# One set of squares for two chained RMS norms, and the residual normalised inside the next matmul pass

## The chip, the cores and the metric

The kernel runs on one core of a Trainium2 chip. The metric is the device time of one execution in microseconds (us), taken as the median of several runs. Besides those runs one execution was profiled.

## What is computed

Two blocks follow one another on 16 meta tokens and 256 sequence tokens with a model width of 1024. What matters here is the joint between them:

```python
    h = h + peer_ffn(rmsnorm(h, norm_ffn_w[l]), ...)
    return rmsnorm(h, norm_final_w)[:, N_META:]     # end of the first block, eps 1e-5
...
    # second block: its own 16 meta tokens stand in front of the 256 rows
    h = jnp.concatenate([meta_tokens_2, x], axis=1)
    h = h + 0.5 * _swiglu(_rms_norm(h, ln_ffn1[0]), ffn1_wi[0], ffn1_wo[0])   # eps 1e-6
```

Here rmsnorm(x, w) is x / sqrt(mean(x*x) + eps) * w over the width. So at the joint the residual h is normalised once with norm_final_w (the result is the new residual), and that result is normalised again with ln_ffn1 before it enters the first matmul of a gated feed-forward layer of width 2816.

## The kernel before, in words

Activations lie transposed: h is a tile of 128 partitions by 8 blocks (k = 0 to 7) of 128 features by T = 272 token columns, the first 16 of them (META) the meta tokens. Weights stream from memory through a ring of four slots of 128x1024 float32, one slot being one unit. SyncE (SP) issues the load of a unit when the matmuls of the unit four before it are done (semaphore unit_done). To multiply nearly in float32 with fast passes, each operand is split into a rounded high part and a low remainder: ScalarE (ACT) writes the unit's high part to w_hi (part_high, L420), VectorE (DVE) the remainder to ring_lo (part_low, L426), and TensorE (PE) does three matmuls for each block (split, L533 to L535): high by high, low by high, high by low. The activations are split alike into hw_hi and hw_lo.

The joint stands after the loop up, the last stage of the expert layer of the first block. Its order on the engines, written out by hand, is:

- PE: the last up unit (L834), 16 transposes of the layer's output (L852), then stats("final") (L546): eight float32 matmuls with a constant matrix of 1/1024 give the mean of squares of h, in PSUM bank 4.
- DVE: the remainders of units 0 and 1 of ffn1_in (queued in the tail of up), two copies (L1618), eight additions of the transposed output to h (L1621), the reciprocal of the root (invert, L1207), eight multiplications that write the normalised residual h (L1626), and then gain eight times: hw_hi = h * ln_ffn1 (L1213) and hw_lo = h * ln_ffn1 - hw_hi (L1214).
- ACT: squares of each block of h (L1926), the root (L1931), squares of each block of the normalised h, and the high part of unit 2.
- GpSimd (POOL): adds the eight blocks of squares into one (L2367), writes some small constants (L2386 to L2395), and later adds a mask to sixteen tiles of attention bias (L2400), one for each pair of feed-forward units.
- SP: when the transposes are done, loads the mask and 3.3 MB of attention bias (L488 to L492), and then the ring's units 4 and on of ffn1_in (L444).

The second norm's factor is not needed before the matmuls: ffn1_in multiplies h * ln_ffn1 unnormalised, and every result column is multiplied with rstd when DVE takes it out of PSUM (L1645). Only unit 0 waits block by block for hw_lo (normed_before); after it comes one matmul over the summed squares (summed_stats, L552), then root and reciprocal. In ffn1_in DVE does for each unit: take the result out (L1645), write the remainder of the unit after next (L426), and for each second unit multiply the two halves of the gate and split the product (L1653, L1657, L1659). This runs as group(it), of four units each: group 0 written out, groups 1 to 10 in a loop.

Of the kernel before, what the change touches and what calls it, by code (L numbers as in the profile page):

```python
# [14 lines left out]
P = 128  # L15
# [106 lines left out]
def build(nc, a, out):  # L122
# [3 lines left out]
    with ExitStack() as ctx:  # L126
# [102 lines left out]

        SUMMED = {n: i for i, n in enumerate(["peer", "ffn1", "a", "ffn2", "ffn3", "b", "ffn4"])}  # L230
        NORM = {n: i for i, n in enumerate(["mix", "peer", "final", "ffn1", "a", "ffn2", "ffn3", "b", "ffn4"])}

# [277 lines left out]
        def _(pe):  # L510
# [29 lines left out]

            def stats(norm, c0, matrix="mean_d"):

                n = NORM[norm]
                for k in range(KD):
                    pe.wait_ge(sq_ready, 8 * n + k + 1)
                    last = nc.tensor.matmul(ps[:, 4, c0:T], C(matrix), sq[:, k, c0:T], start=k == 0, stop=k == KD - 1)  # L546
                last.then_inc(stat_ready, 1)

            def summed_stats(norm, c0):
# [15 lines left out]
            def loop_8(name, parts, n, norm=None, c0=0):  # L565

                u0, o0 = SPLIT0[name], OUT0[name]
                pe.wait_ge(acc_free, o0)
                if norm:
                    for s in range(RING):  # L570
                        pe.wait_ge(acc_free, o0 + s - 3)
                        split(u0 + s + 1, s, acc_bank(s, n), *parts, normed_before=8 * (NORM[norm] - 1) if s == 0 else None)
# [275 lines left out]
            for j in range(KD):  # L848
# [5 lines left out]
                last.then_inc(y_acc, 1)  # L854
            pe.wait_ge(h_ready, 2)
            stats("final", META)


# [114 lines left out]
            for e in range(16):  # L973
                straight("a_in", e, normed(0), T, normed_before=None if e else 8 * (NORM["a"] - 1))
# [74 lines left out]
            for e in range(5):  # L1049
                straight("b_in", e, normed(0), T, normed_before=None if e else 8 * (NORM["b"] - 1))  # L1050
# [144 lines left out]
        def _(dve):  # L1195
# [411 lines left out]
            with dve.Fori(0, UNITS["up"] // RING - 1) as it:  # L1607
                for s in range(RING):
                    low("up", s + 2, it)
                    hidden_low(it, s + 2)  # L1610
            for s in range(UNITS["up"] - RING, UNITS["up"]):
                low("up", s + 2)
# [4 lines left out]
            for half in range(2):  # L1617
                V_.tensor_copy(y_tok[:, 1, half * 512:(half + 1) * 512], ps[:, 2 + half, :]).then_inc(y_tok_ready, 1)  # L1618
            for j in range(KD):
# [4 lines left out]
            dve.wait_ge(meta_loaded, 16)  # L1624
# [4 lines left out]
            dve.wait_ge(h_ready, 16)  # L1629
            for k in range(KD):  # L1630
                gain(VEC["ln_ffn1"], k, 0)


            def ffn(f, c0, base):
# [6 lines left out]
                def group(it, first):  # L1641
                    for s in range(RING):
# [19 lines left out]
                group(0, True)  # L1662
                with dve.Fori(1, FF_CHUNKS // 2) as it:
                    group(it, False)
                add_three(f"ffn{f}_out", base, c0)

# [253 lines left out]
        def _(act):  # L1920
# [175 lines left out]
            for half in range(2):  # L2096
                A_(y_tok[:, 0, half * 512:(half + 1) * 512], ps[:, half, :], ACT.Copy).then_inc(y_tok_half, 1)
            squares("final", META, h_ready, 0)
            root("final", META, EPS_1)
            squares("ffn1", 0, h_ready, 8)  # L2100

            def ffn(f, c0):
                high(f"ffn{f}_in", 2)
                root(f"ffn{f}", c0, EPS_2)
                o0 = OUT0[f"ffn{f}_in"]
# [222 lines left out]
        def _(pool):  # L2330
# [53 lines left out]

            sum_squares("ffn1", 0)
            nc.gpsimd.memset(pair_mean[:, :], 0.0)  # L2386
# [109 lines left out]
```

## Time and profile before

| What | Value |
|---|---|
| Median of 3 runs | 2374.51 us (2373.65 to 2376.01) |
| The profiled execution's own time | 2369.07 us |
| Its span on the core | 2367.3 us |
| Mean granted clock of PE | 0.973 of full speed |
| PE busy, share of the span | 2241.8 us, 95% |
| DVE busy | 1634.0 us, 69% |
| ACT busy | 1159.0 us, 49% |
| POOL busy | 268.5 us, 11% |

Times of instructions count from the start of the span. An engine's busy time leaves out waits. The granted clock is the share of TensorE's full clock that the chip let through: 1.00 is 2.4 GHz and 0.50 is 1.2 GHz. A float32 matmul call shows as two MATMUL records.

### The profile page before, as it was taken

To read this page: it belongs to the slowest core of one execution; us is meant where nothing else is said; L and a number is where in the kernel's file an instruction comes from. 1 tells how busy PE (TensorE), PEld (TensorE's weight loads), DVE (VectorE), ACT (ScalarE), POOL (GpSimd) and SP (SyncE) were. 2 spreads that over 40 slices of the span, in tenths; PEclk is the share of its full clock that TensorE was granted. 3 is DMA by queue.
4 is the path that set the end of the run, shared out by engine and by line. 5 is a ranking of instruction groups with operands and counts; after the bars stand their busy time and mean duration, and the time that the engine had idled before them with its cause. 6 is when DMAs were issued, how large, how long until landed. Compare 5 with 4: busy or idle time off the path is not lost.

```text
span 2367.3 us, 43157 instructions
## 1 busy us (share of the span) xinstructions
PE 2241.8 (95%) x15584; PEld 2053.9 (87%) x15584; DVE 1634.0 (69%) x2950; ACT 1159.0 (49%) x1661; POOL 268.5 (11%) x177
## 2 busy tenths in 40 slices
PE   6988999999997899999989999999999999999999
PEld 5977799999996788888789998789999999558999
DVE  6699668999948855555687664666667666366764
ACT  4433237777777655555534443533444444444443
POOL 3652010000005400000021010010010000201000
PEclk8998999999998999999989999889999999999999
DMA  3432365566563166666655553135565555203555
GB/s 127 147 110 67 113 187 170 185 186 186 183 183 116 40 190 188 187 187 190 192 166 170 178 174 118 54 108 176 170 186 176 170 181 165 72 18 111 184 185 178
DMA packets 107970, 359.48 MB, mean 152 GB/s; under 512 B 12992, under 2 KB 21568, under 8 KB 107760
## 3 DMA queue, kind: packets, MB, share of 16 engines
q1 hardware_dynamic: 105792, 354.04, 48.4%
q10 hardware_dynamic: 2096, 4.36, 0.5%
q8 instruction: 50, 0.82, 0.1%
q14 instruction: 32, 0.26, 0.0%
HBM read 356.22 MB, written 6.46 MB: 153 GB/s over the span
## 4 chain that ended last, share of the span: by engine, by line
PE 85%; DVE 9%; issue 2%; ACT 2%; DMA 1%; POOL 1%; SPq 0%; DVEq 0%; ACTq 0%; POOLq 0%
PE ps L533 20%; PE ps L535 19%; PE ps L534 19%; PE ps L834 15%; DVE ps L1338 2%; PE ps L1075 1%; DVE hot_keys L1575 1%; PE ps L759 1%; PE ps L1150 1%; PE ps L1109 1%; PE ps L813 1%; DVE ring_lo L426 0%; PE ps L1126 0%; DVE big L1882 0%; ACT w_hi L420 0%
## 5 line engine op out<-in xcount | busy, mean ns | idle before, releaser
L533 PE MATMUL ps<-hw_hi,w_hi 128*128 128x272 f32 (+1 forms) x3112 | 901.2, 290 | 34.0 <-DVE hw_lo L1214 11.4
L535 PE MATMUL ps<-hw_hi,ring_lo 128*128 128x272 f32 (+1 forms) x3112 | 894.2, 287 | 0.0
L534 PE MATMUL ps<-hw_lo,w_hi 128*128 128x272 f32 (+1 forms) x3112 | 892.9, 287 | 0.0
L420 ACT ACTIVATE w_hi<-ring 128x1024 fp32r<-128x1024 f32 x629 | 664.4, 1058 | 448.7 <-DMA ring<-in_ffn_in_dram 142.9
L426 DVE TENSOR_TENSOR ring_lo<-ring,w_hi 128x1024 fp32r<-128x1024 f32 x589 | 732.4, 1244 | 219.6 <-ACT w_hi L420 215.7
L533 PEld LDWEIGHTS ps<-hw_hi,w_hi 128*128 128x128 f32 x3112 | 594.3, 191 | 48.1 <-issue 27.4
L535 PEld LDWEIGHTS ps<-hw_hi,ring_lo 128*128 128x128 f32 x3112 | 594.3, 191 | 0.0
L534 PEld LDWEIGHTS ps<-hw_lo,w_hi 128*128 128x128 f32 x3112 | 593.1, 191 | 0.4
L834 PE MATMUL ps<-w_hi,hid_parts 128*128 128x512 f32 x1024 | 279.7, 395 | 2.3 <-DVE hid_parts L1602 2.3
L834 PEld LDWEIGHTS ps<-w_hi,hid_parts 128*128 128x128 f32 x1024 | 192.8, 188 | 47.5 <-issue 2.5
L533 PE MATMUL ps<-gated_hi,w_hi 128*128 128x272 f32 (+1 forms) x704 | 201.7, 287 | 3.6 <-DVE big L1645 3.6
L535 PE MATMUL ps<-gated_hi,ring_lo 128*128 128x272 f32 (+1 forms) x704 | 201.2, 286 | 0.0
L534 PE MATMUL ps<-gated_lo,w_hi 128*128 128x272 f32 (+1 forms) x704 | 200.8, 285 | 0.0
L2367 POOL TENSOR_TENSOR sq<-sq 128x272 f32<-128x272 f32 (+1 forms) x49 | 55.0, 1123 | 1235.6 <-ACT sq L2128 479.2
L834 PE MATMUL ps<-ring_lo,hid_parts 128*128 128x512 f32 x512 | 160.5, 395 | 0.0
L1645 DVE TENSOR_TENSOR big<-ps,rstd 128x272 f32<-128x272 f32 (+1 forms) x176 | 77.0, 437 | 113.7 <-PE ps L535 108.6
L533 PEld LDWEIGHTS ps<-gated_hi,w_hi 128*128 128x128 f32 x704 | 132.4, 188 | 4.5 <-issue 4.5
L534 PEld LDWEIGHTS ps<-gated_lo,w_hi 128*128 128x128 f32 x704 | 132.5, 188 | 0.0
L535 PEld LDWEIGHTS ps<-gated_hi,ring_lo 128*128 128x128 f32 x704 | 132.3, 188 | 0.0
L2065 ACT ACTIVATE hid_parts<-big 128x256 fp32r (+1 forms) x128 | 53.4, 418 | 130.3 <-PE ps L834 126.7
L834 PEld LDWEIGHTS ps<-ring_lo,hid_parts 128*128 128x128 f32 x512 | 96.5, 188 | 22.5
L2375 POOL TENSOR_TENSOR diff<-con,slot_t 128x1024 f32<-128x1024 f32 x32 | 64.6, 2023 | 441.1 <-DVE slot_t L1553 420.0
(387 smaller groups left out, 2474.9 us busy)
## 6 DMA issues: line engine op xcount, KB each, us to landing
ring<-in_ffn_in_dram SPq DMA_DIRECT2D x176, 512.0 KB, 3.5
ring<-in_down_dram SPq DMA_DIRECT2D x128, 512.0 KB, 3.5
ring<-in_up_dram SPq DMA_DIRECT2D x128, 512.0 KB, 3.5
ring<-in_ffn_out_dram SPq DMA_DIRECT2D x96, 512.0 KB, 3.5
ring<-in_a_in_dram SPq DMA_DIRECT2D x24, 512.0 KB, 3.5
ring<-in_xbc_dram SPq DMA_DIRECT2D x16, 512.0 KB, 3.6
ring<-in_conf_dram SPq DMA_DIRECT2D x16, 512.0 KB, 3.5
ring<-in_mix_out_dram SPq DMA_DIRECT2D x16, 512.0 KB, 3.5
```

The source lines that it names most:

```text
L420: nc.scalar.activation(w_hi[:, u % RING, :], ring[:, u % RING, :], ACT.Copy).then_inc(hi_done, 1)
L426: eng.tensor_tensor(ring_lo[:, u % RING, :], ring[:, u % RING, :], w_hi[:, u % RING, :].bitcast(F32), ALU.subtract).then_inc(split_done, 1)
L533: nc.tensor.matmul(bank_out, w_hi[:, b, w], hi(k0 + k), start=start and k == 0, stop=False)
L534: nc.tensor.matmul(bank_out, w_hi[:, b, w], lo(k0 + k), start=False, stop=False)
L535: last = nc.tensor.matmul(bank_out, ring_lo[:, b, w], hi(k0 + k), start=False, stop=stop and k == m - 1)
L759: last = nc.tensor.matmul(ps[:, (0, 1, 2, 5)[j % 4], (j // 4) * SEQ:(j // 4 + 1) * SEQ], ring[:, u % RING, k * P:(k + 1) * P], mix[:, KD * ...
L834: last = nc.tensor.matmul(ps[:, 2 * t + half, :], hid_parts[:, part, t * P:(t + 1) * P], weight[:, s, half * 512:(half + 1) * 512], start= ...
L1338: relay(V_.scalar_tensor_tensor(sums[k % 2], x, V("conf_w", j * CONF_TAPS + k), sums[k % 2], ALU.mult, ALU.add), k == CONF_TAPS - 1)
L1645: V_.tensor_tensor((up_a, up_b)[s % 2][:, p, c0:T], ps[:, s, 0:T - c0], rstd[:, c0:T], ALU.mult).then_inc(acc_free, 1)
L2065: A_(hid_parts[:, c % PARTS, :], at(hid, it * 4 + c), ACT.Copy).then_inc(hid_hi_done, 1)
L2367: nc.gpsimd.tensor_tensor(sq[:, 0, c0:T], sq[:, 0, c0:T], sq[:, k, c0:T], ALU.add).then_inc(sq_sum, 1)
L2375: nc.gpsimd.tensor_tensor(diff[:, b, :, :], bc(C("iota"), 1, 8), bc(keys, 2, P), ALU.subtract).then_inc(hot_diff, 1)
```

## The change

Both norms are now made from one set of squares. With r the factor of the first norm, the mean of squares of the second is r*r times the mean of norm_final*norm_final*h*h; the two factors together come to one root, of the mean of (norm_final squared + 1e-6) * h*h, plus 1e-11. So the raw sum h, times the product of both gains (gain_1), is what ffn1_in multiplies, and the eviction of ffn1_in applies one joint factor.

- In the tail of the up loop DVE makes gain_1, the weights weight_1, a constant, the meta columns of hw_hi and hw_lo, and the squares of the meta columns: eight small instructions. ACT loads the table of Sqrt there, with one instruction of a single column.
- Each block of h is, after its addition, scaled into hw_hi by ACT (a copy with a scale per partition), squared by ACT, and DVE writes hw_lo two blocks behind the additions.
- PE first does eight matmuls over the meta squares (16 columns), then runs unit 0 block by block, and from block 4 on puts between the blocks two float32 matmuls for each block of squares: one with 1/1024, for the final norm alone (bank 5), and one with weight_1 spread over 128 columns (bank 4). The sums of blocks 4 to 7 follow after unit 0.
- ACT takes three roots in place of two. DVE takes the reciprocal of the joint root as before. The residual itself is normalised later: in groups 1 and 2 of ffn1_in, written out for this, DVE takes one more reciprocal (256 columns) and multiplies one block of h in each of the eight units.
- POOL no longer sums squares for this norm. The order on SP is unchanged.

```diff
+            def ffn1_first(u0, bank_out, hi, lo):
+                n = 8 * NORM["ffn1"]
+                def final_sums(k):
+                    if k == 0:
+                        pe.wait_ge(h_ready, 4)
+                    pe.wait_ge(sq_ready, n + k + 1)
+                    nc.tensor.matmul(ps[:, 5, 0:SEQ], C("mean_d"), sq[:, k, META:T], start=k == 0, stop=k == KD - 1)
+                    return nc.tensor.matmul(ps[:, 4, META:T], weight_1[:, k:k + 1].broadcast_to([P, P]), sq[:, k, META:T],
+                                            start=k == 0, stop=k == KD - 1)
+                pe.wait_ge(h_ready, 2)
+                for k in range(KD):
+                    nc.tensor.matmul(ps[:, 4, 0:META], C("mean_d"), meta_sq[:, k, :], start=k == 0, stop=k == KD - 1)
+                pe.wait_ge(split_done, u0 + 1)
+                for k in range(KD):
+                    pe.wait_ge(hw_ready, n + k + 1)
...
+                    if k >= 4:
+                        final_sums(k - 4)
+                for k in range(4, KD):
+                    last = final_sums(k)
+                last.then_inc(stat_ready, 1)
...
+            dve.wait_ge(meta_loaded, 16)
+            link(V_.tensor_tensor(gain_1, nf, g1, ALU.mult))
+            link(V_.scalar_tensor_tensor(weight_1, nf, 1 / D, nf, ALU.mult, ALU.mult))
+            link(V_.tensor_scalar(weight_1, weight_1, EPS_2 / D, None, ALU.add))
+            link(V_.memset(eps_both, EPS_1 * EPS_2))
...
+            link(V_.tensor_tensor(scaled, h_meta, bc(g1, 2, META), ALU.mult))
+            link(V_.tensor_copy(hw_hi[:, :, 0:META], scaled))
+            link(V_.tensor_tensor(hw_lo[:, :, 0:META], scaled, hw_hi[:, :, 0:META].bitcast(F32), ALU.subtract))
+            link(V_.tensor_tensor(meta_sq, h_meta, h_meta, ALU.mult))
...
-            invert("final", META)
...
+            add_y(0)
+            add_y(1)
             for j in range(KD):
-                V_.scalar_tensor_tensor(h[:, j, META:T], h[:, j, META:T], V("norm_final", j), rstd[:, META:T],
+                if j + 2 < KD:
+                    add_y(j + 2)
+                first_lo(j)
+            def final_norm(j):
+                if j == 0:
+                    dve.wait_ge(h_ready, KD + 1)
+                    link(V_.reciprocal(h_rstd, h_rstd))
+                V_.scalar_tensor_tensor(h[:, j, META:T], h[:, j, META:T], V("norm_final", j), h_rstd,
                                         ALU.mult, ALU.mult).then_inc(h_ready, 1)
-            for k in range(KD):
-                gain(VEC["ln_ffn1"], k, 0)
...
+                        if f == 1 and isinstance(it, int) and it:
+                            final_norm((it - 1) * RING + s)
...
+            A_(table_in, eps[EPS_2], ACT.Sqrt)
...
-            squares("final", META, h_ready, 0)
-            root("final", META, EPS_1)
-            squares("ffn1", 0, h_ready, 8)
+            for k in range(KD):
+                act.wait_ge(h_ready, k + 1)
+                A_(hw_hi[:, k, META:T], h[:, k, META:T], ACT.Copy, scale=gain_1[:, k:k + 1]).then_inc(hw_high, 1)
+                A_(sq[:, k, META:T], h[:, k, META:T], ACT.Square).then_inc(sq_ready, 1)
...
+                    act.wait_ge(stat_ready, NORM["ffn1"] + 1)
+                    A_(std[:, 0:META], ps[:, 4, 0:META], ACT.Sqrt, bias=eps[EPS_2])
+                    A_(std[:, META:T], ps[:, 4, META:T], ACT.Sqrt, bias=eps_both).then_inc(std_ready, 1)
+                    A_(q_a[:, 0, 0:SEQ], ps[:, 5, 0:SEQ], ACT.Sqrt, bias=eps[EPS_1]).then_inc(h_ready, 1)
...
-            sum_squares("ffn1", 0)
+            pool.wait_ge(sq_ready, 8 * NORM["ffn1"] + KD)
```

## Rows read from the trace of the kernel before

**Rows 1.** Page, the chain that ended last, by engine

```profile
PE 85%; DVE 9%; issue 2%; ACT 2%; DMA 1%; POOL 1%; SPq 0%; DVEq 0%; ACTq 0%; POOLq 0%
```

**Rows 2.** The same chain in order of time: start us, us, what

```profile
1177.83 3.47 PE ps L546 x16
1181.83 1.76 DVE rstd L1207
1183.62 5.29 DVE h L1626 x8
1192.22 1.92 DVE hw_hi L1213
1199.42 0.47 PE ps L552 x2
```

**Rows 3.** Timeline of PE: start us, us, line, operation

```profile
1190.87 0.56 PE L533 MATMUL ps<-hw_hi,w_hi 128*128 128x272 f32 x1 [9.58 <-DVE hw_lo L1214]
1199.52 0.49 PE L533 MATMUL ps<-hw_hi,w_hi 128*128 128x272 f32 x1
1202.72 0.29 PE L533 MATMUL ps<-hw_hi,w_hi 128*128 128x272 f32 x1
```

**Rows 4.** Timeline of PE, 16-column matmuls against a full stationary tile

```profile
77.46 0.38 PE L640 MATMUL ps<-big,con 128*128 128x16 f32 x2
77.68 0.38 PE L638 MATMUL ps<-big,con 128*128 128x16 f32 x2
```

**Rows 5.** Timelines of DVE and ACT, and DVE's group of L1214

```profile
1176.56 2.74 DVE L1621 TENSOR_TENSOR h<-ps,h 128x256 f32<-128x256 f32 x8 [0.15 <-PE ps L852]
...
1177.01 2.74 ACT L1926 ACTIVATE sq<-h 128x256 f32<-128x256 f32 x8 [0.99 <-DVE h L1621]
...
267.33 4.05 ACT L2031 ACTIVATE big<-big,vec 128x256 f32<-128x256 f32 x8 [0.98 <-DVE big L1463]
...
L1214 DVE SCALAR_TENSOR_TENSOR hw_lo<-h,vec,hw_hi x56: 483/502/1025, 273.0 to 2171.5; 128x272 fp32r<-128x272 f32 x40, 128x256 fp32r<-128x256 f32 x16
```

**Rows 6.** Timelines of ACT, DVE and PE, end of the up loop

```profile
1164.56 1.06 ACT L420 ACTIVATE w_hi<-ring 128x1024 fp32r<-128x1024 f32 x1 [0.26 <-DMA ring<-in_up_dram]
...
1164.44 0.43 DVE L1602 TENSOR_TENSOR hid_parts<-big,hid_parts 128x256 fp32r<-128x256 f32 x1 [0.40 <-ACT hid_parts L2065]
...
1168.69 1.10 PE L834 MATMUL ps<-w_hi,hid_parts 128*128 128x512 f32 x4
```

**Rows 7.** ACT's line L2192, a table load and one column

```profile
L2192 ACT ACT_TABLE_LOAD  x1: 1283/1283/1283, 1531.7 to 1531.7; - x1
L2192 ACT ACTIVATE big<-con x1: 203/203/203, 1533.0 to 1533.0; 128x1 f32<-128x1 f32 x1
```

**Rows 8.** Timeline of DVE in steady ffn1_in, and the group of L1626

```profile
1221.42 0.44 DVE L1645 TENSOR_TENSOR big<-ps,rstd 128x272 f32<-128x272 f32 x1 [0.88 <-PE ps L535]
1221.78 1.22 DVE L426 TENSOR_TENSOR ring_lo<-ring,w_hi 128x1024 fp32r<-128x1024 f32 x1
1224.80 1.79 DVE L426 TENSOR_TENSOR ring_lo<-ring,w_hi 128x1024 fp32r<-128x1024 f32 x1
1227.47 0.44 DVE L1645 TENSOR_TENSOR big<-ps,rstd 128x272 f32<-128x272 f32 x1 [0.88 <-PE ps L535]
...
L1626 DVE SCALAR_TENSOR_TENSOR h<-h,vec,rstd x8: 479/732/983, 1183.6 to 1187.9; 128x256 f32<-128x256 f32 x8
```

**Rows 9.** Windows: length; PE, PEld, DVE, ACT, POOL busy; granted clock; DMA share; GB/s

```profile
1184.00:1185.00 1.00, 0.00 (x0) 0.00 (x0) 1.00 (x4) 0.87 (x3) 0.00 (x0) 0.84 1.12 364
1198.00:1199.00 1.00, 1.00 (x5) 0.77 (x5) 0.96 (x3) 0.00 (x0) 0.00 (x0) 0.83 0.00 0
...
1474.00:1475.00 1.00, 0.81 (x6) 0.81 (x7) 0.62 (x1) 1.00 (x4) 0.00 (x0) 0.91 0.00 0
```

**Rows 10.** DMA issues, 1177 to 1200 us: KB each, us to landing

```profile
big<-bias_rows SPq DMA_DIRECT2D x1, 2176.0 KB, 11.5
ring<-in_ffn_in_dram SPq DMA_DIRECT2D x1, 512.0 KB, 3.4
```

More of the change, by code:

```diff
@@ L228, in chain @@
             return link, relay
-        SUMMED = {n: i for i, n in enumerate(["peer", "ffn1", "a", "ffn2", "ffn3", "b", "ffn4"])}
-        NORM = {n: i for i, n in enumerate(["mix", "peer", "final", "ffn1", "a", "ffn2", "ffn3", "b", "ffn4"])}
+        fresh = vec[:, VEC["conf_w"]:VEC["conf_w"] + 3 * KD]
+        gain_1, weight_1, eps_both, table_in = fresh[:, 0:KD], fresh[:, KD:2 * KD], fresh[:, 16:17], fresh[:, 17:18]
+        meta_sq = vec[:, VEC["conf_w"] + 3 * KD:VEC["conf_w"] + 3 * KD + KD * META].rearrange("p (k t) -> p k t", t=META)
+        SUMMED = {n: i for i, n in enumerate(["peer", "a", "ffn2", "ffn3", "b", "ffn4"])}
+        NORM = {n: i for i, n in enumerate(["mix", "peer", "ffn1", "a", "ffn2", "ffn3", "b", "ffn4"])}
         w_heads = sb("w_heads", [P, KD, 8])
@@ L571, in loop_8 @@
                         pe.wait_ge(acc_free, o0 + s - 3)
-                        split(u0 + s + 1, s, acc_bank(s, n), *parts, normed_before=8 * (NORM[norm] - 1) if s == 0 else None)
+                        if norm == "ffn1" and s == 0:
+                            ffn1_first(u0, acc_bank(s, n), *parts)
+                            continue
+                        split(u0 + s + 1, s, acc_bank(s, n), *parts, normed_before=8 * NORM[norm] if s == 0 else None)
                         if s == 0:
@@ L854, in _ @@
                 last.then_inc(y_acc, 1)
-            pe.wait_ge(h_ready, 2)
-            stats("final", META)
+            def ffn1_first(u0, bank_out, hi, lo):
[13 more added lines that the diff above has]
+                    pe.wait_ge(hw_ready, n + k + 1)
+                    w = slice(k * P, (k + 1) * P)
+                    nc.tensor.matmul(bank_out, w_hi[:, 0, w], hi(k), start=k == 0, stop=False)
+                    nc.tensor.matmul(bank_out, w_hi[:, 0, w], lo(k), start=False, stop=False)
+                    last = nc.tensor.matmul(bank_out, ring_lo[:, 0, w], hi(k), start=False, stop=k == KD - 1)
+                    if k == KD - 1:
+                        last.then_inc(unit_done, 1)
+                    if k >= 4:
[3 more added lines that the diff above has]
+                last.then_inc(stat_ready, 1)
             def ffn(f, c0):
@@ L1610, in _ @@
                     hidden_low(it, s + 2)
+            nf, g1 = (vec[:, VEC[n]:VEC[n] + KD] for n in ("norm_final", "ln_ffn1"))
+            dve.wait_ge(meta_loaded, 16)
[3 more added lines that the diff above has]
+            link(V_.memset(eps_both, EPS_1 * EPS_2))
+            h_meta, scaled = h[:, :, 0:META], std[:, 0:P].rearrange("p (k t) -> p k t", t=META)
+            link(V_.tensor_tensor(scaled, h_meta, bc(g1, 2, META), ALU.mult))
+            link(V_.tensor_copy(hw_hi[:, :, 0:META], scaled))
+            link(V_.tensor_tensor(hw_lo[:, :, 0:META], scaled, hw_hi[:, :, 0:META].bitcast(F32), ALU.subtract))
+            link(V_.tensor_tensor(meta_sq, h_meta, h_meta, ALU.mult))
             for s in range(UNITS["up"] - RING, UNITS["up"]):
@@ L1618, in _, with add_y @@
                 V_.tensor_copy(y_tok[:, 1, half * 512:(half + 1) * 512], ps[:, 2 + half, :]).then_inc(y_tok_ready, 1)
-            for j in range(KD):
+            def add_y(j):
                 dve.wait_ge(y_acc, j // 2 * 2 + 2)
@@ L1622, in _, with first_lo @@
                                  ALU.add).then_inc(h_ready, 1)
-            invert("final", META)
-            dve.wait_ge(meta_loaded, 16)
-            for j in range(KD):
-                V_.scalar_tensor_tensor(h[:, j, META:T], h[:, j, META:T], V("norm_final", j), rstd[:, META:T],
+            def first_lo(k):
+                dve.wait_ge(hw_high, KD + k + 1)
+                V_.scalar_tensor_tensor(hw_lo[:, k, META:T], h[:, k, META:T], gain_1[:, k:k + 1], hw_hi[:, k, META:T].bitcast(F32),
+                                        ALU.mult, ALU.subtract).then_inc(hw_ready, 1)
+            add_y(0)
+            add_y(1)
+            for j in range(KD):
+                if j + 2 < KD:
+                    add_y(j + 2)
+                first_lo(j)
+            h_rstd = q_a[:, 0, 0:SEQ]
+            def final_norm(j):
[3 more added lines that the diff above has]
+                V_.scalar_tensor_tensor(h[:, j, META:T], h[:, j, META:T], V("norm_final", j), h_rstd,
                                         ALU.mult, ALU.mult).then_inc(h_ready, 1)
-            dve.wait_ge(h_ready, 16)
-            for k in range(KD):
-                gain(VEC["ln_ffn1"], k, 0)
             def ffn(f, c0, base):
@@ L1662, in ffn @@
                 group(0, True)
-                with dve.Fori(1, FF_CHUNKS // 2) as it:
+                if f == 1:
+                    group(1, False)
+                    group(2, False)
+                with dve.Fori(3 if f == 1 else 1, FF_CHUNKS // 2) as it:
                     group(it, False)
+                if f == 1:
+                    dve.wait_ge(h_ready, 2 * KD + 1)
                 add_three(f"ffn{f}_out", base, c0)
```

13 lines of the change are left out of this document (5 added, 8 removed).

## The prediction

> **What bounds the kernel now.** I read the page's chain first: TensorE's work makes 85% of it, and DVE's 9% [rows 1]. So what DVE does beside the matmuls costs nothing, and what matters is where PE stands still for it. The same chain in order of time shows one such place: the joint of the two blocks. After the transposes PE sums the squares until 1181.30 (1177.83 + 3.47), and then the chain leaves PE: reciprocal 1.76 us, eight multiplications of the residual 5.29 us, the scaling and splitting of the blocks, one of which is held up to 1.92 us [rows 2]. PE's timeline gives the size: it waits 9.58 us in front of unit 0 of ffn1_in and reaches unit 1 only at 1199.52 [rows 3]. The clock makes it worse: it falls in the second from 1184 (mean 0.84, afterwards 0.50), about three us into the idle stretch, and comes back in the second from 1198 (0.83) [rows 9], so unit 0 runs almost wholly at 1.2 GHz. From unit 1 on PE runs unit after unit; one takes 3.20 us (1202.72 - 1199.52) [rows 3]. The measure of the change is therefore the start of unit 1, and what happens behind it.
>
> **The new front, step by step.** The end of the transposes, 1177.83, stays: nothing ahead of it on the path moves (the additions in the tail of up come below).
>
> PE first runs eight matmuls over the meta squares. The nearest rows are 16-column matmuls against a full tile: 0.22 us a call [rows 4], so 1.8 us, to 1179.6.
>
> Meanwhile the blocks are made. The first square starts at 1177.01 and eight take 2.74, 0.34 each [rows 5]. The copy with a scale from memory has no row; it lies between a square (0.34) and L2031, which takes scale and bias from memory (4.05 / 8 = 0.51) [rows 5]. I take 0.42, half way. A block then costs ACT 0.76 us. DVE needs 0.34 for an addition (2.74 / 8) and 0.50 for a low part, with some overlap, so it keeps about the same pace [rows 5]. Block 4 is ready at 1177.01 + 4 x 0.76 + 0.5 + 0.5 = 1181.1, and block 7 at 1183.3. DVE's wait for each high part holds up the next addition behind it, which is two blocks ahead of ACT's need, so the wait does not feed back.
>
> PE needs 3.20 / 8 = 0.40 for a block of unit 0, so four blocks from 1179.6 end at 1181.2, when block 4 is just ready. From there PE itself is the slower one: a block plus two float32 sums of 3.47 / 8 = 0.43 each [rows 2] takes 1.27 us against 0.76 to 0.85 for the feeding. Left from 1181.2 are four blocks, 1.6 us, and sixteen sums, 6.9 us: 1189.7. So **unit 1 starts at 1189.7 instead of 1199.52, 9.8 us earlier.** With the dear copy it is 0.3 less. The spread stationary column has no row either; the bounds are the cost of an ordinary tile and twice that for its eight sums, 3.5 us more. I take the ordinary one, because it is the same matmul with another address step.
>
> **Behind the start of unit 1.** Root and reciprocal start from the last sum, as before from L552, but the root of the meta columns stands in front: 0.20 us as for one column [rows 7]. Unit 0 comes out of PSUM that much later relative to unit 1; between 0 and 0.2 on the path, I take 0.1. The third root and the load of the next table stand behind, where ACT had waited for DVE.
>
> **The residual, moved into groups 1 and 2**, costs DVE a reciprocal of 1.76 [rows 2] and eight multiplications. They took 0.48 us at the least, 0.73 at the median and 0.98 at the most [rows 8], the slow ones while POOL summed squares beside them. In the groups POOL works once in a pair of units, and not at that point, so I take the least; back to back an instruction counts some 0.08 less than it lasts (L1645 lasts 0.44, its follower starts 0.36 later) [rows 8]. That is 1.76 + 8 x 0.40 = 5.0 us. The room: a pair of units lasts 6.05 us (1221.42 to 1227.47), and DVE stands idle for 0.88 of it [rows 8], so 3.5 us in four pairs. Besides, a remainder ends at 1226.59 (1224.80 + 1.79) and is needed when PE begins the next unit, at about 1227.4, so DVE may run 0.8 late unseen. Left is 5.0 - 3.5 - 0.8 = **0.7 us of stall**. The bounds are 0, and 5.3 if every multiplication takes 0.98.
>
> **Edits at nothing, and their cover.** In the tail of up ACT is free at 1164.30 (1164.56 - 0.26). The table load, 1.28, and its one column, 0.20 [rows 7], push the high part of 1.06 to end at 1166.84; a remainder of 1.22 [rows 8] and a hidden remainder of 0.43 end at 1168.6. PE needs them when it begins the next up unit, half way through the row of four matmuls, at about 1169.2 [rows 6]. So 0.6 us are spare. DVE's eight small instructions start at 1164.87; none has over 128 columns, so each costs less than the 0.43 of 256 columns [rows 6]; at 0.2 each they end before the high part, and at 0.43 they would cost PE 0.8. I take 0.
>
> On this table load a rule can be weighed: the load takes 1.28 us, and ACT goes on at 1533.0, at once when a load from 1531.7 has ended [rows 7]. The Trainium skill (ScalarE: Activation LUTs, What ACT_TABLE_LOAD costs) adds a drain of about 1.38 us to each load. By that rule PE would stand still for some 0.8 us in the tail, and the gain would be 8.2 instead of 9.0.
>
> SP's order is unchanged, but unit 4's load, behind unit 0, is now issued at about 1185 and meets the big bias copy, which takes 11.5 us to land [rows 10]; it had filled the queues (share 1.12) while PE was idle [rows 9]. With the old times the copy ends at 1191.2, and the load lands 3.4 later at worst, at 1194.6 [rows 10]. High part and remainder, 1.06 + 1.79, make unit 4 ready at about 1197.5. PE wants it at 1189.7 + 3 x 3.20 = 1199.3. So nothing is lost, with 1.8 us to spare. POOL is freed of seven additions and writes its constants from about 1183; they can slow the remainder of unit 2, which is not needed until 1192.9.
>
> **Sum:** 9.8 - 0.1 - 0.7 = 9.0 us. In the profiled execution (2369.07) that gives 2360.1. The three runs lie about 5.4 higher, with a median of 2374.51, and the difference is carried over: **2365.5**.
>
> **Rivals.**
>
> *DVE becomes the bound.* For it: DVE has only 0.88 us idle in a pair, and POOL works on there. With the median 0.73 the stall is 1.76 + 5.8 - 4.3 = 3.3, the gain 6.4: 2368.1. Against it: the slow multiplications had POOL beside them all the time.
>
> *DVE gives back everything.* The moved work does not fit beside the pairs at all, so that the change in effect only moves the wait: eight at 0.98 and the reciprocal make 9.6 us, gain about 0: 2374.4. It needs that idle time and lateness count for nothing, which the rows speak against.
>
> *The clock falls for a part of unit 0.* PE now gets its blocks one by one behind 16-column matmuls. For it: at 1474 the clock fell in the middle of matmuls that came behind a short wait (mean 0.91 in that second) [rows 9]. Against it: here PE has work without a break from 1175.9 on. If some 3 us of work run at 1.2 GHz, they cost 3 more: 2368.5. The Trainium skill (TensorE: Matmul & The Clock Gate, A second HAM failure mode: psum-queue depth-cycling) holds that short idles between groups of matmuls can make the clock swing.
>
> *Slower: the low clock lasts.* Place: from the meta matmuls on, through unit 0, its sums and units 1 and 2. Its price is the work there at full speed once more, 3.2 + 6.9 + 6.4 = 16.5 us, so 7.5 us are lost: 2382. It decides from the point where the low clock has covered 9 us of work. Against it: in the old unit 0 the clock came back while that unit still ran.
>
> **How the numbers follow.** Forecast 0.70; DVE as the bound 0.14; the clock for a part 0.07; everything given back 0.05; the low clock lasting 0.04. A difference of 0.2%, 4.7 us, is about what a measurement of this kernel can tell from no change. The first three lie beyond it on the fast side, 0.91; the fourth is "same"; the last is slower. The range: at the fast end no stall at all and 1.5 us for the spread of the runs, 2363.0; at the slow end the upper bound of DVE's stall, 5.3, which leaves 4.4, so 2370.0. That takes in the first three cases.
>
> **What would show it.** Unit 1's first matmul about 11.9 us behind the end of the transposes (21.7 before); no PE wait above 1 us between them; a granted clock of 1.00 throughout; sums at 0.43 a call; multiplications of about 0.48 in groups 1 and 2, with under 1.5 us of PE waits for a remainder there; no new PE wait in the tail of up nor in front of unit 4. Wrong would be a clock of 0.50 after 1178, sums clearly dearer than 0.43, or PE waits of several us in groups 1 and 2.

## The result and the profile after

The changed kernel takes 2359.33 us (median of 8 runs, 2355.00 to 2364.66). The kernel before, now with five more runs beside it, takes 2372.89 (median of 8, 2366.14 to 2376.01). The ratio is 0.9956, with a 95% interval of 0.9938 to 0.9975. The forecast was 2365.5, with a range of 2363.0 to 2370.0: the sign is the one foretold, but the time lies below the range. The profiled execution of the changed kernel took 2357.33 us, with a span of 2355.5.

The page's chain by engine has hardly moved, as must be with a change of ten microseconds; it answers to [rows 1]:

```profile
PE 85%; DVE 9%; issue 2%; ACT 2%; DMA 1%; POOL 0%; DVEq 0%; SPq 0%; ACTq 0%
```

PE's timeline at the joint answers to [rows 3]. L851 are the transposes, L869 the sums of the meta squares, L874 to L876 unit 0, L863 and L864 the two sums of each block, L537 the first matmuls of units 1 and 4 (start us, us, engine, line, operation, names, shapes; in brackets a wait and what ended it):

```profile
1179.93 1.97 PE L851 MATMUL ps<-con,big 128*128 128x128 f32 x16 [1.03 <-DVE big L1657]
1181.74 1.86 PE L869 MATMUL ps<-vec,con 128*128 128x16 f32 x16
1183.44 0.37 PE L874 MATMUL ps<-hw_hi,w_hi 128*128 128x272 f32 x1
...
1185.55 0.59 PE L863 MATMUL ps<-sq,con 128*128 128x256 f32 x2
1185.98 0.59 PE L864 MATMUL ps<-sq,vec 128*128 128x256 f32 x2
...
1193.15 0.59 PE L864 MATMUL ps<-sq,vec 128*128 128x256 f32 x2
1193.39 0.48 PE L537 MATMUL ps<-hw_hi,w_hi 128*128 128x272 f32 x1
...
1203.02 0.39 PE L537 MATMUL ps<-hw_hi,w_hi 128*128 128x272 f32 x1 [0.16 <-DVE ring_lo L430]
```

The wait of 9.58 us is gone, and no wait stands between the transposes and unit 4. From the first transpose to unit 1 it is 13.46 us (1193.39 - 1179.93), against 23.66 before: 10.20 us less. PE's windows by 8 us (stretch; length; busy and records; granted clock; DMA share; GB/s) show the clock that stood at half in [rows 9]:

```profile
1176.00:1184.00 8.00, 6.97 (x49) 1.00 0.56 169
1184.00:1192.00 8.00, 8.00 (x47) 1.00 1.06 330
1192.00:1200.00 8.00, 8.00 (x60) 1.00 0.69 230
1200.00:1208.00 8.00, 7.84 (x62) 1.00 0.50 140
```

ACT's timeline: the tail of up with the table load written by hand, the two instructions that a block now costs, and the roots, which wait 5.99 us for the last sum. It answers to the copies and the table load of [rows 5, 7]:

```profile
1168.27 1.28 ACT L2149 ACT_TABLE_LOAD   x1
1169.57 0.20 ACT L2149 ACTIVATE vec<-con 128x1 f32<-128x1 f32 x1
...
1181.09 0.51 ACT L2159 ACTIVATE hw_hi<-h,vec 128x256 fp32r<-128x256 f32 x1 [1.06 <-DVE h L1661]
1181.50 0.40 ACT L2160 ACTIVATE sq<-h 128x256 f32<-128x256 f32 x1
1181.81 0.49 ACT L2159 ACTIVATE hw_hi<-h,vec 128x256 fp32r<-128x256 f32 x1
...
1193.78 0.27 ACT L2168 ACTIVATE std<-ps,con 128x16 f32<-128x16 f32 x1 [5.99 <-PE ps L864]
```

DVE's timeline: first and last of the eight small instructions in the tail of up, unit 4's remainder, and the residual's reciprocal and first two multiplications in group 1. It answers to [rows 8]:

```profile
1168.74 0.16 DVE L1641 TENSOR_TENSOR vec<-vec 128x8 f32<-128x8 f32 x1
...
1170.45 0.29 DVE L1649 TENSOR_TENSOR vec<-h 128x128 f32<-128x128 f32 x1
...
1200.88 2.08 DVE L430 TENSOR_TENSOR ring_lo<-ring,w_hi 128x1024 fp32r<-128x1024 f32 x1
...
1207.83 1.75 DVE L1681 RECIPROCAL big<-big 128x256 f32<-128x256 f32 x1
1209.61 0.49 DVE L1682 SCALAR_TENSOR_TENSOR h<-h,vec,big 128x256 f32<-128x256 f32 x1
...
1211.49 0.48 DVE L1682 SCALAR_TENSOR_TENSOR h<-h,vec,big 128x256 f32<-128x256 f32 x1
```

What all this gives at the joint is read over a longer stretch, from the first transpose to the first head sum of the attention behind the feed-forward (L871 before). It was 230.26 us (the expectations below say 230.2) and is 220.51: **9.75 us less**, 10.20 in front less 0.45 given back behind unit 1. The forecast for the same was 9.0. Yet the two medians stand 13.6 apart, and the spans 11.8. So the question for the experiments was double: are the parts of these 9.75 us what the prediction took them for, and where do the rest, and the miss, come from?

For the second question each profile is split in two: the joint, as just defined, and all the rest of the span. All fourteen profiles of this study:

| Profile | Joint, us | Span, us | Rest, us |
|---|---|---|---|
| before | 230.3 | 2367.3 | 2137.0 |
| before, second and third profile | 231.0, 230.1 | 2367.1, 2369.2 | 2136.1, 2139.1 |
| changed kernel | 220.5 | 2355.5 | 2135.0 |
| changed kernel, second and third profile | 220.5, 220.5 | 2357.2, 2363.8 | 2136.7, 2143.3 |
| b1_warm | 230.3 | 2372.2 | 2141.9 |
| a2_half_sums | 217.1 | 2357.9 | 2140.8 |
| a3_no_table | 220.6 | 2359.5 | 2138.9 |
| a4_norms_at_once | 222.9 | 2359.7 | 2136.8 |
| a5_fast_sums | 217.1 | 2353.0 | 2135.9 |
| a6_early_bias | 220.5 | 2364.5 | 2144.0 |
| fast sums and early bias (a7, a9) | 216.4, 216.4 | 2355.6, 2352.7 | 2139.2, 2136.3 |

In its three profiles the changed kernel's joint repeats to 0.1 us, and that of the kernel before to 0.2, but for the 231.0. The rest runs over 9 us, from 2135.0 to 2144.0, and the unchanged programs alone cover most of that.

### The profile page after: what moved, and what is told of

Same layout as the page of the kernel before. It is cut to its first block, busy times and chain, and to the rows that moved or that the text cites. A ratio compares the mean times of both kernels' runs of the same rounds, so it can differ in the third digit from the quotient of the medians.

```text
span 2355.5 us, 43175 instructions
## 1 busy us (share of the span) xinstructions
PE 2239.3 (95%) x15614; PEld 2050.1 (87%) x15614; DVE 1628.4 (69%) x2950; ACT 1158.4 (49%) x1663; POOL 262.9 (11%) x170
## 4 chain that ended last, share of the span: by engine, by line
PE 85%; DVE 9%; issue 2%; ACT 2%; DMA 1%; POOL 0%; DVEq 0%; SPq 0%; ACTq 0%
PE ps L537 20%; PE ps L539 19%; PE ps L538 19%; PE ps L833 15%; DVE ps L1365 2%; DVE hot_keys L1602 1%; PE ps L1102 1%; PE ps L758 1%; PE ps L1177 1%; DVE ring_lo L430 1%; PE ps L1136 1%; PE ps L812 0%; PE ps L1153 0%; DVE big L1940 0%; ACT w_hi L424 0%
## 5 line engine op out<-in xcount | busy, mean ns | idle before, releaser
L537 PE MATMUL ps<-hw_hi,w_hi 128*128 128x272 f32 (+1 forms) x3104 | 895.0, 288 | 25.7 <-POOL ring_lo L430 6.3
L537 PEld LDWEIGHTS ps<-hw_hi,w_hi 128*128 128x128 f32 x3104 | 590.2, 190 | 38.5 <-issue 20.4
L537 PE MATMUL ps<-gated_hi,w_hi 128*128 128x272 f32 (+1 forms) x704 | 201.7, 287 | 3.6 <-DVE big L1696 3.6
L1696 DVE TENSOR_TENSOR big<-ps,rstd 128x272 f32<-128x272 f32 (+1 forms) x176 | 76.9, 437 | 109.8 <-PE ps L539 105.0
L2433 POOL TENSOR_TENSOR sq<-sq 128x272 f32<-128x272 f32 (+1 forms) x42 | 48.7, 1159 | 854.4 <-ACT sq L2194 479.1
L537 PEld LDWEIGHTS ps<-gated_hi,w_hi 128*128 128x128 f32 x704 | 132.4, 188 | 4.5 <-issue 4.5
```

The costliest lines, as they stand in the source:

```text
L537: nc.tensor.matmul(bank_out, w_hi[:, b, w], hi(k0 + k), start=start and k == 0, stop=False)
L1696: V_.tensor_tensor((up_a, up_b)[s % 2][:, p, c0:T], ps[:, s, 0:T - c0], rstd[:, c0:T], ALU.mult).then_inc(acc_free, 1)
L2433: nc.gpsimd.tensor_tensor(sq[:, 0, c0:T], sq[:, 0, c0:T], sq[:, k, c0:T], ALU.add).then_inc(sq_sum, 1)
```

## The experiments

**The sixteen sums, half of them left out (a2).** The eight sums for the final norm go; the residual is scaled by the other root.

```diff
-                    nc.tensor.matmul(ps[:, 5, 0:SEQ], C("mean_d"), sq[:, k, META:T], ...)
...
-                    A_(q_a[:, 0, 0:SEQ], ps[:, 5, 0:SEQ], ACT.Sqrt, bias=eps[EPS_1]).then_inc(h_ready, 1)
+                    A_(q_a[:, 0, 0:SEQ], ps[:, 4, META:T], ACT.Sqrt, bias=eps[EPS_1]).then_inc(h_ready, 1)
```

> Leaves out the eight float32 sums for the final norm alone; its root is taken from the other bank, so the residual is scaled by another factor. Theory (TensorE's own work bounds unit 0 from block 4 on): unit 1 starts 3.4 to 3.5 us sooner, about 10.0 us behind the first transpose. Rival (the feeding by ScalarE and VectorE bounds): under 1.5 us sooner.

Its PE timeline:

```profile
1176.64 1.97 PE L851 MATMUL ps<-con,big 128*128 128x128 f32 x16 [1.05 <-DVE big L1656]
...
1186.65 0.48 PE L537 MATMUL ps<-hw_hi,w_hi 128*128 128x272 f32 x1
```

Unit 1 starts 10.01 us behind the first transpose, 3.45 sooner than in the changed kernel, and the attention's head sum comes 3.4 sooner. Eight sums are 8 x 0.43 = 3.44 us. So every one of these sums lies on the path at its full length, and within these 3.4 us nothing else (the feeding by ACT and DVE, the roots) takes its place. Behind them something does: a5, below, starts unit 1 another 1.2 us sooner and still has its head sum at 217.1, like a2.

**The clock kept up in the kernel before (b1).** 72 matmuls without use stand between the transposes and unit 0.

```diff
+            pe.wait_ge(h_ready, 8)
+            pe.wait_ge(split_done, SPLIT0["ffn1_in"] + 1)
+            for i in range(72):
+                nc.tensor.matmul(ps[:, 6, 0:T], w_hi[:, 0, 0:P], w_hi[:, 0, 0:T], start=True, stop=True)
```

> The kernel before, with 72 extra matmuls behind the sums of the final norm, about 9 us, into an unused bank, so that TensorE does not stand idle and keeps its clock; the result is untouched. Theory (in the kernel before unit 0 was held by VectorE's blocks, the low clock cost little): granted clock 1.00 through unit 0, unit 1 only 0.3 to 0.6 us sooner, at about 23.2 us behind the first transpose. Rival (the low clock was a large part of the 10 us): unit 1 3 us or more sooner.

Its PE timeline, with the dummies (L860), unit 0's first block and unit 1's first matmul:

```profile
1175.74 1.97 PE L852 MATMUL ps<-con,big 128*128 128x128 f32 x16 [1.12 <-ACT big L2101]
...
1180.82 9.37 PE L860 MATMUL ps<-w_hi 128*128 128x272 f32 x72
1190.84 0.37 PE L533 MATMUL ps<-hw_hi,w_hi 128*128 128x272 f32 x1 [0.65 <-DVE hw_lo L1218]
...
1199.49 0.49 PE L533 MATMUL ps<-hw_hi,w_hi 128*128 128x272 f32 x1
```

Unit 1 starts 23.75 us behind the first transpose (23.66 before), and the head sum comes at 230.3, as before. So the 0.3 to 0.6 us that were expected did not come, and the clock did not stay at 1.00 either. The first two blocks of unit 0 ran at the full clock (0.37 us for the first matmul against 0.56); then, after a wait of 1.81 us, the granted clock was 0.50 for some three us. That leaves b1 a partial test. The trace of the kernel before decides: this is the weight load (engine PEld) of unit 0's last block there.

```profile
1198.77 0.19 PEld L533 LDWEIGHTS ps<-hw_hi,w_hi 128*128 128x128 f32 x1 [0.23 <-DVE hw_lo L1214]
```

At the end of unit 0 PE waited for DVE, although most of the unit had run at 1.2 GHz. So the prediction's sentence that the clock makes the joint worse was wrong for the profile it spoke of: what the change won there it won from DVE's chain, not from the clock.

**The table load by hand taken out (a3).**

```diff
-            A_(table_in, eps[EPS_2], ACT.Sqrt)
```

> Without the instruction of one column that loads the table of Sqrt in the tail of up; nothing else differs. Theory (ScalarE stands idle for 6 us ahead of the three roots, so the load that is then made there is hidden): first transpose to unit 1 again 13.4 to 13.5 us, roots at the same distance from the sums, first transpose to the first head sum 220.3 to 220.8. Rival (the load waits for the sums, as the roots do): the joint root 1.3 us later, 1.0 to 1.3 us more in front of units 3 and 4.

ACT's timeline of a3: the load now stands right in front of the root that needs it.

```profile
1188.01 1.28 ACT L2167 ACT_TABLE_LOAD   x1
1194.01 0.28 ACT L2167 ACTIVATE std<-ps,con 128x16 f32<-128x16 f32 x1 [4.71 <-PE ps L864]
```

The joint is as long as with it (220.55 us against 220.51), and unit 1 comes at 13.49 against 13.46. The load takes 1.28 us from a wait of 5.99 and leaves 4.71. This part of the change is worth nothing: PE is still at its sums when ACT has long been idle.

**The residual's normalising at one place (a4).** The reciprocal and all eight multiplications stand behind the first unit of group 1.

```diff
-                            final_norm((it - 1) * RING + s)
+                            for j in range(KD if it == 1 and s == 0 else 0):
+                                final_norm(j)
```

> All eight multiplications of the residual and their reciprocal stand at one place, behind the remainder of unit 6 in group 1, instead of one a unit; nothing is left out. Theory (VectorE may run about 0.8 us late unseen, and the rest stalls TensorE): 5.0 us at once gives a stall of about 4 us in front of unit 7 or 8, so first transpose to first head sum 224 us against 220.6. Rival (the results waiting in four banks and the ring hide it): under 1.5 us more.

DVE's and PE's timelines of a4:

```profile
1206.20 1.75 DVE L1681 RECIPROCAL big<-big 128x256 f32<-128x256 f32 x1
1207.98 3.26 DVE L1682 SCALAR_TENSOR_TENSOR h<-h,vec,big 128x256 f32<-128x256 f32 x8
...
1211.51 1.22 DVE L430 TENSOR_TENSOR ring_lo<-ring,w_hi 128x1024 fp32r<-128x1024 f32 x1
```

```profile
1212.78 0.39 PE L537 MATMUL ps<-hw_hi,w_hi 128*128 128x272 f32 x1 [2.06 <-DVE ring_lo L430]
```

The joint is 222.9, 2.4 longer. Neither number that was expected came. The work itself is the 5.0 us of the forecast (1206.20 to 1211.24). PE waits 2.06 us in front of unit 7, and by the starts of its units (14.8 us from unit 6 to unit 10, where four units without a wait take 12.1) it loses 2.7 up to unit 10. So one place alone hides 2.3, where the prediction's idle of 0.88 and lateness of 0.8 make 1.7. DVE has somewhat more room in these groups than [rows 8] were read to show, and spreading the work over eight units is worth 2.4 us.

**The sums in the fast pass (a5).** The squares and both weights are written as fp32r, the type of the other matmuls' parts, so that a call shows one record in place of two.

```diff
-                    nc.tensor.matmul(ps[:, 5, 0:SEQ], C("mean_d"), sq[:, k, META:T], ...)
-                    return nc.tensor.matmul(ps[:, 4, META:T], weight_1[:, k:k + 1].broadcast_to([P, P]), sq[:, k, META:T], ...)
+                    nc.tensor.matmul(ps[:, 5, 0:SEQ], mean_r.broadcast_to([P, P]), sq_r[:, k, META:T], ...)
+                    return nc.tensor.matmul(ps[:, 4, META:T], weight_r[:, k:k + 1].broadcast_to([P, P]), sq_r[:, k, META:T], ...)
...
+            link(V_.tensor_copy(weight_r, weight_1))
+            link(V_.tensor_copy(mean_r, C("mean_d", 1)))
...
-                A_(sq[:, k, META:T], h[:, k, META:T], ACT.Square).then_inc(sq_ready, 1)
+                A_(sq_r[:, k, META:T], h[:, k, META:T], ACT.Square).then_inc(sq_ready, 1)
```

> The squares and their weights rounded for the fast matmul pass, so that the sixteen sums cost TensorE one pass instead of four; nothing is left out. Theory (the sums are on the path from block 4 on): a sum 0.12 to 0.13 us instead of 0.43, unit 0 then waits for its blocks, and unit 1 starts about 8.8 us behind the first transpose instead of 13.46, so 4.5 us faster than the changed kernel, ratio about 0.994. Rival (a spread stationary column is slow in the fast pass, or the blocks come later): at most 1 to 2 us.

PE's timeline of a5, with one block's two sums, then units 1 and 3:

```profile
1183.18 0.28 PE L868 MATMUL ps<-sq_r,vec_r 128*128 128x256 f32 x1
1183.30 0.28 PE L869 MATMUL ps<-sq_r,vec_r 128*128 128x256 f32 x1
...
1185.65 0.29 PE L542 MATMUL ps<-hw_hi,w_hi 128*128 128x272 f32 x1
...
1192.37 0.36 PE L542 MATMUL ps<-hw_hi,w_hi 128*128 128x272 f32 x1 [0.52 <-DVE ring_lo L435]
```

And its chain behind that:

```profile
1184.82 9.28 DMA ring<-in_ffn_in_dram
1194.12 1.07 ACT w_hi L429
1195.22 1.24 DVE ring_lo L435
1196.50 0.39 PE ps L542
```

A sum starts 0.12 us behind the last instead of 0.43, and unit 1 comes at 8.83 us, 4.63 sooner. Of that 3.4 are left at the head sum (217.1). PE now waits 0.52 for unit 3 and 0.87 for unit 4, and the second wait ends with a ring load of 9.28 us behind the bias copy. So unit 1 came where it was expected, but the 4.5 us in all did not; in time (five runs, median 2359.81; ratio 0.9966, 0.9952 to 0.9979, against 0.9951 for the changed kernel on the same chip) nothing of them showed. Such a gain is smaller than what the rest of the kernel adds or takes from run to run.

**The bias loaded earlier (a6), and both together (a7).** The mask and 11 of 16 heads of the bias are loaded in the up loop, one head behind each weight.

```diff
-            stream("up", 1)
-            stream("ffn1_in", 0, 1)
-            sp.wait_ge(y_acc, KD)
+            stream("up", 1, 16)
...
+            for i in range(11):
+                stream("up", 16 + i, 17 + i)
+                load_bias(5 + i, 6 + i)
+            stream("up", 27)
+            stream("ffn1_in", 0, 1)
+            sp.wait_ge(y_acc, KD)
+            load_bias(0, 5)
```

> The changed kernel with the mask and eleven of sixteen heads of the attention bias loaded in the up loop, one head for four units, and only five heads (1.0 MB) at the joint. Theory (in the changed kernel unit 4's load lands in time behind the bias): unit 4's load lands some 1.5 to 2 us sooner after its issue, and nothing else moves, first transpose to first head sum 220.2 to 220.8; the up loop is as long as before. Rival (the bias copy does hold unit 4): over 1 us less.

> Sums in the fast pass and the bias loaded early, both; nothing is left out. With the fast sums alone unit 1 started 8.8 us behind the first transpose, but the load of unit 4 then took 9.3 us behind the bias, and 217.1 to the first head sum was left. Theory (that load was the only new wait): it lands in about 3.5 to 5 us, TensorE no longer waits in front of unit 4, and first transpose to first head sum is 215.7 to 216.3, 14 us less than before. Rival (another wait stands right behind, such as VectorE's chain from the reciprocal): 217 as with the fast sums alone.

In a6 the joint is 220.5, unit 1 at 13.48: no change. Unit 4's load takes 3.4 us there (6.7 in the changed kernel's joint, so 3.3 less where 1.5 to 2 were expected), and no one had been waiting for it. With the fast sums it is another thing: a7 has the joint at 216.4, 0.7 less than a5, and the wait of 0.87 for unit 4 is down to 0.16, not quite the 216.3 and the absent wait that were expected:

```profile
1192.04 0.36 PE L550 MATMUL ps<-hw_hi,w_hi 128*128 128x272 f32 x1 [0.53 <-DVE ring_lo L435]
1195.45 0.39 PE L550 MATMUL ps<-hw_hi,w_hi 128*128 128x272 f32 x1 [0.16 <-DVE ring_lo L435]
```

What is left is the chain from root and reciprocal through high part and remainder. The slow sums covered the bias copy, which becomes a bound only when they are gone. a7 took 2354.45 us (six runs) against 2368.79 for the kernel before on its chip, a ratio of 0.9934 (0.9920 to 0.9948).

**The same programs again (a1, a8, b2, b3, a9).** The changed kernel twice more, the kernel before twice more, and a7's program once more.

> The changed kernel once more. Theory (the change is worth what the joint shows, and the rest is the clock in stages it does not touch): from the first transpose to unit 1's first matmul 13.4 to 13.6 us (23.66 before), the stretch from there to the first head sum of the attention within 0.6 us of before, ratio of the times 0.9950 to 0.9972; the attention stage (first head sum to last statistics matmul) may last 130 or 135 us, whichever the clock gives. Rival (the change also shortens the attention behind it, 13.6 us in all): the attention stage again 4 us shorter than the 135.0 of before, ratio about 0.9943.

> The kernel before, unchanged, profiled a second time. Theory (the spread of its runs comes from where TensorE's clock falls in stages that the change does not touch): the joint is the same to 0.2 us, 23.7 us from the first transpose to unit 1's first matmul and 230.2 to the attention's first head sum; the span differs from the first profile's 2367.3 by up to 8 us, and whatever it differs by lies in stages whose granted clock differs. Rival (the spread comes from the joint, whose waits the change removes): the joint itself is longer by some us where the span is longer.

> The kernel before, unchanged, profiled a third time. The same two theories, with the same numbers: 23.7 and 230.2 us at the joint whatever the span is, against a joint that is longer in the longer execution.

> The changed kernel, unchanged, profiled a third time and timed once more. Theory: 13.5 and 220.5 us at the joint as in its first two profiles; a median of 2359 or so, with runs over 5 to 10 us; a ratio of 0.995 to 0.997 to the kernel before on the same chip. Rival (the larger gain, beyond 11 us, is the change's own): a ratio that stays at 0.9956 or below and never nearer to 9 us.

> The version with the cheaper sums and the earlier bias, unchanged, timed beside the changed kernel on the same chip. From the joint alone (8.8 against 13.5 us to unit 1, 216.4 against 220.5 to the first head sum) it should be 4 us faster than the changed kernel and 13.8 faster than the kernel before: a ratio near 0.994. If the clock in other stages decides more than the joint, the two medians may stand as near as 1 us or as far as 8 us apart.

The joints are in the table above. In b3, the longest span of the three of before, the joint is the shortest. In b2 it is 0.7 longer than in the first profile (where the same to 0.2 was expected), with a span 0.2 shorter: the low clock lasted there through all of unit 0 and the matmul over the summed squares, so there it did cost something. The rival (the spread comes from the joint) falls. The changed kernel's first and third profile differ by 8.3 us in span, all of it in the rest. PE's windows of both, in the attention and near the end, first those of the first profile:

```profile
1460.00:1480.00 20.00, 18.70 (x131) 0.91 0.19 63
...
1540.00:1560.00 20.00, 20.00 (x116) 0.75 0.30 90
2120.00:2140.00 20.00, 18.01 (x107) 1.00 0.00 1
2140.00:2160.00 20.00, 19.07 (x162) 1.00 0.59 184
```

The same of the third profile (a8):

```profile
1460.00:1480.00 20.00, 18.70 (x117) 0.78 0.18 54
...
1540.00:1560.00 20.00, 20.00 (x97) 0.68 0.22 59
2120.00:2140.00 20.00, 17.99 (x88) 0.92 0.00 1
2140.00:2160.00 20.00, 19.75 (x136) 0.83 0.33 106
```

PE is as busy, but its clock lower, and it gets through fewer records. The attention (first head sum to its last sums, L968 before) took 130.6 us in the one and 135.0 in the other; all that comes after it 824.5 and 830.5. The program is the same, and so are the waits of the joint, to 0.2 us. The second profile (a1) has 133.8 in the attention, and the kernel before has 135.0, 132.2 and 135.0. So the 4.4 us by which the attention of the first profile was shorter than before are not the change's own, and a1's rival falls. What makes the clock fall in one execution and not in the next was not tried and stays open.

The times beside these profiles:

| Version | Median, runs | Before on the same chip, runs | Difference | Joint's share |
|---|---|---|---|---|
| changed kernel | 2359.33, 8 | 2372.89, 8 | 13.6 | 9.8 |
| changed kernel, a1 | 2358.64, 5 | 2368.70, 9 | 10.1 | 9.7 |
| changed kernel, a8 | 2358.47, 8 | 2369.36, 13 | 10.9 | 9.7 |
| a5 | 2359.81, 5 | 2368.70, 9 | 8.9 | 13.2 |
| a7 | 2354.45, 6 | 2368.79, 11 | 14.3 | 13.9 |
| a9 | 2355.09, 6 | 2369.36, 13 | 14.3 | 13.9 |

Difference less share is 3.8, 0.4, 1.2, -4.3, 0.4 and 0.4, in the mean 0.3: beyond the joint these show no gain of the change's own. The ratio of a8 is 0.9946 (0.9928 to 0.9963), outside the 0.995 to 0.997 that was expected and where its rival had put it; its interval holds both, and what speaks against the rival is the rest of the span, which is no shorter than before. All runs of the kernel before but the first three have a median of 2368.75 (38 runs), all of the changed kernel 2358.58 (21): 10.2 apart. In the first row the 2372.89 holds the three runs that the prediction started from; the five others have a median of 2367.26, and against these the difference is 7.9. The interval of a single comparison is 6 to 11 us wide. The version of a7 and a9 has the lowest medians of the study; between it and the changed kernel lie 4.2 us (a7's median against a1's, on two chips) and 3.4 (a9 and a8, on one chip), against 4.1 from the joint. Only the joint shows a difference of this size clearly.

## Why the prediction missed

**The step that failed** is the last one of the sum: "The three runs lie about 5.4 higher, with a median of 2374.51, and the difference is carried over". The prediction took the three runs as the level of the kernel and the profiled execution as a low one. It is the other way round. Without those three, 38 runs of the kernel before were timed in this study: 2364.40 to 2378.98, median 2368.75. The profiled execution, 2369.07, lies in their midst, and only 8 of the 38 are as high as the lowest of the three, 2373.65. The sum against the profile's own time, 2369.07 - 9.0 = 2360.1, stands in the prediction, and the median came to 2359.33. Of the miss of 6.2 us the carried 5.4 are this step; the other 0.7 is the joint, which gave 9.75 for 9.0. That the profiled execution lay so near the middle is luck, as single executions lie over 14 us apart. Why three runs in a row were high isn't settled: if runs were independent, three in a row at that height would come about once in a hundred times (8/38 to the third power), so something common to them may have raised them; that profiles of one program differ by 8.3 us outside the joint, with the clock lower in the longer one, is what the table and the windows show.

**The range failed by the same step.** It was laid around the carried level and allowed 1.5 us for the spread of the runs, when the three lay within 2.4 us. (By its own terms its fast end comes to 2363.3, not 2363.0.) The profile held a clue: its own execution lay 4.6 us under the lowest of them.

**The front** was right to 0.4 us: 9.8 foretold, 10.2 measured. Its parts: the meta sums start 1.81 us behind the first transpose, not at the end of the last one, 1.97 behind it, and take 1.70 for 1.8 (1183.44 - 1181.74); four blocks with their sums and the other eight sums take 8.3 for 8.5 (1185.07 to 1193.39); a block costs ACT 0.71 for 0.76 (1181.81 - 1181.09 = 0.72 in the first), since the copy with a scale goes on after 0.41 for 0.42; the sums take 0.43 a call, and those with the spread column as much as the others, so the ordinary price was the right end of that bound. a2 shows that they lie on the path at full length.

**Behind unit 1** 0.45 us were given back for 0.8 foretold (0.1 for the root, 0.7 for DVE): unit 9 starts 25.17 us behind unit 1, against 24.72 before, and from there on the two run alike. The root's part is 0.14, at unit 4, ahead of the residual's work. DVE's part is 0.3, in front of unit 8, whose remainder lasted until 1215.38:

```profile
1213.40 1.98 DVE L430 TENSOR_TENSOR ring_lo<-ring,w_hi 128x1024 fp32r<-128x1024 f32 x1
1215.43 0.19 PEld L537 LDWEIGHTS ps<-hw_hi,w_hi 128*128 128x128 f32 x1 [0.27 <-DVE ring_lo L430]
```

The multiplications took 0.47 to 0.49 as assumed, though POOL's additions are near. So the term of 0.7 was more than twice too large, as its room was read too small; a4 has 2.3 at one place for 1.7. The trace shows a reason that the prediction left out: its [rows 8] come from the loop, and groups 1 and 2 are now written out. From the gate's product to the next result out of PSUM DVE takes 1.53 us in the loop (L1653 at 1222.91, L1645 at 1224.44, before) and 1.16 in a written-out group (L1706 at 1211.89, L1696 at 1213.05), so each pair has 0.37 us more. That and the 0.88 would cover all of the work; what is left in front of unit 8 goes with a remainder of 1.98 us there, where [rows 8] have 1.79. The rival in which DVE becomes the bound needed 0.73 a multiplication, and that didn't come.

**Unit 4** was to have 1.8 us to spare, and PE waited 0.16 for it. The bias copy did take 11.7 us and held a ring load for 6.7, less than the worst case assumed. But the load wasn't what came last (a6): its remainder ran 2.08 us instead of 1.23 while POOL added to the bias, and the reciprocal stood ahead of all. That remainder is as slow in the kernel before (2.08 us from 1206.88), and PE's weight load waited 0.29 us for it there. New is 0.14: unit 4 starts 9.63 us behind unit 1 against 9.49, as much as the root of the meta columns puts back the first result out of PSUM (2.95 us behind unit 1 against 2.81). POOL's writing of constants slowed unit 2's remainder too, to 2.60, harmlessly, as foretold. The Trainium skill (Advanced Engine Details and Errata, VectorE Performance Modes) notes that VectorE's second SBUF port is shared with GpSimd, so that GpSimd's instructions and VectorE's in a two-port mode can block each other. Unit 4's remainder would fit that in size (it is 0.85 us longer than 1.23, beside an addition of 1.08 us that POOL began 0.09 us earlier), but whether it runs in such a mode no run here shows.

**Edits at nothing** cost nothing. The eight small instructions took 2.0 us together (1168.74 to 1170.74), 0.06 to 0.29 each, and PE's only wait between 1150 and 1190 is the 1.03 in front of the transposes, which was there before. As to the table load: the next ACTIVATE starts 0.02 us behind its end (1168.27 + 1.28 = 1169.55, then 1169.57), and the load starts as soon as ACT's instruction before it ends (1168.26). By the Trainium skill's rule (ScalarE: Activation LUTs, What ACT_TABLE_LOAD costs) a drain of 1.38 us comes with each load; the trace of this case shows none here, and the measurement decides.

**The clock rivals** fell: 1.00 from 1176 to 1208, through the 16-column matmuls, the blocks fed one by one and the sums. The short idles by which the Trainium skill (TensorE: Matmul & The Clock Gate, A second HAM failure mode: psum-queue depth-cycling) would have the clock swing didn't arise here, since PE had no wait from the first transpose to unit 4. That the low clock had cost time in the profile before was, however, wrong (see b1); in b2 it did cost 0.7.

## What to carry to other kernels

A chain through several engines ahead of a stage can be shortened by giving the bound engine raw data and correcting at its output. Price the extra matmuls by what a call takes in the type they run in: here sixteen float32 sums were half of the new front (6.9 of 13.46 us), and the fast pass with an earlier bulk copy gave another 4.1 us at the joint.

When one profiled execution and a few runs disagree by more than the edit is worth, put the forecast between them and the range around both. Compare versions by the length of the stage touched, which in all but one profile repeated to 0.2 us where the total ran over more than ten.

## What was not expected

- The total of an unchanged program ran from 2364.40 to 2378.98 us in 38 runs on a single core, and 2352.59 to 2365.79 in 21 runs of the changed one, while the changed kernel's joint repeated to 0.1 us. Between two of its profiles the difference goes with windows whose granted clock is 0.68 or 0.75, 0.83 or 1.00.
- A float32 sum costs the same, 0.379 us a record, with its stationary operand spread from one column as with a full tile.
- A ring load of 512 KB that takes 3.4 us alone took 6.7 and 9.28 behind the bias copy, on the same queue.
- Keeping the clock at 2.4 GHz through an idle stretch of 9 us (b1) gained nothing, as the next unit was fed block by block and the clock fell again within it.
